# Split products in the hybrid projection and a diagonal matrix of reciprocals in attention

### What does this kernel compute?

```python
def hybrid_mixer(a_lat, a_ctx, w_in, ...):
    qa_l, ka_l, va_l, za_l, g_l, be_l, qb_l, kb_l, vb_l = split_hybrid_projection(a_lat @ w_in, ...)
    qa_c, ka_c, va_c, za_c, g_c, be_c, qb_c, kb_c, vb_c = split_hybrid_projection(a_ctx @ w_in, ...)
    _, s_fwd, s_bwd = bidirectional_delta(qa_c, ka_c, va_c, g_c, be_c, zeros, zeros, ctx_out)
    o_lat_a, _, _ = bidirectional_delta(qa_l, ka_l, va_l, g_l, be_l, s_fwd, s_bwd, True)
    k_all, v_all = concat(kb_c, rope(kb_l)), concat(vb_c, vb_l)
    o_lat_b = attend(rope(qb_l), k_all, v_all)
    return concat(delta_readout(o_lat_a, za_l), o_lat_b) @ w_out

def attend(q, k, v):
    s = q @ k.T * B_HEAD_DIM ** -0.5
    return softmax(s) @ v
```

### Which lines change?

From its second slab on the projection uses the three split products. The input's high part comes from ScalarE together with the shift, its low part from VectorE. ScalarE rounds each half slab two chunks ahead; VectorE subtracts for the first two halves, GpSimd for the other eighteen. The gate weights are split too. In attention the exponential goes straight to SBUF; instead of scaling 512 columns of probabilities, VectorE scales a 128x128 identity, and a full product with it takes the place of each transpose. One clearing on GpSimd is done in two parts.

```diff
+    def part(self, s):
+        return self.parts[:, (s - self.by_chunk) % SPLITS, :]
+
     def ready(self, i):
-        return self.split_done, self.split_slabs.index(i) + 1
+        return self.split_done, self.by_chunk + self.split_slabs.index(i) + 1
+
+    def chunk_columns(self, s, half):
+
+        i = self.split_slabs[s]
+        return [x[:, i % RING, :].rearrange("p (k n c) -> p k n c", k=KC, n=2)[:, :, half, :] for x in (self.ring, self.rest)]
+
+    def round_chunk(self, act, s, half, place):
+
+        i = self.split_slabs[s]
+        act.wait_ge(self.loaded[i % RING], 16 * (i // RING + 1))
+        act.activation(place, self.chunk_columns(s, half)[0], ACT.Identity).then_inc(self.rounded, 1)
+
+    def split_chunk(self, eng, s, half, place, handed=False):
+
+        if handed:
+            eng.wait_ge(self.split_done, 2 * s + half)
+        eng.wait_ge(self.rounded, 2 * s + half + 1)
+        whole, rest = self.chunk_columns(s, half)
+        eng.tensor_tensor(rest, whole, place.bitcast(F32), ALU.subtract).then_inc(self.split_done, 1)
+
+    def chunk_ready(self, s, half):
+        return self.split_done, 2 * s + half + 1
...
+        k.hyb.round_chunk(act, 2)
+        k.hyb.round_chunk(act, 3)
         act.wait_ge(*self.ctx_scaled[-1])
+        act.wait_ge(*self.x_scaled[-1])
         act.wait_ge(*self.biased[1])
         for c in range(KC):
-            x = self.a[:, c, 0:T]
-            act.wait_ge(*self.free(c))
-            act.activation(x, x, ACT.Identity, bias=self.mod[:, c:c + 1, 1]).then_inc(self.ctx_ready[c][0], 1)
+            act.activation(self.hi[c][:, 0:T], self.a[:, c, 0:T], ACT.Identity, bias=self.mod[:, c:c + 1, 1])
+            act.activation(self.hi[c][:, T:T2], self.a[:, c, T:T2], ACT.Identity, bias=self.mod[:, c:c + 1, 0])\
+               .then_inc(self.hi_ready[c][0], 1)
...
+        k.hyb.split_chunk(dve, 2)
+        k.hyb.split_chunk(dve, 3)
         take_part(k, dve, 0, self.shift_full, self.part_taken[1], self.biased[1])
         dve.tensor_copy(k.silu_c[:, :, 2:4], self.mod[:, 0:KC, :]).then_inc(self.shift_copied[0], 1)
         dve.wait_ge(*self.x_scaled[-1])
+        dve.wait_ge(*self.ctx_scaled[-1])
         for c in range(KC):
-            x = self.a[:, c, T:T2]
+            dve.wait_ge(*self.hi_ready[c])
             dve.wait_ge(*self.free(c))
-            dve.tensor_scalar(x, x, self.mod[:, c:c + 1, 0], None, ALU.add).then_inc(self.x_ready[c][0], 1)
+            for s in range(SEQS):
+                tokens = slice(s * T, (s + 1) * T)
+                ins = dve.scalar_tensor_tensor(self.lo[:, c, tokens], self.a[:, c, tokens], self.mod[:, c:c + 1, 1 - s],
+                                               self.hi[c][:, tokens].bitcast(F32), ALU.add, ALU.subtract)
+            ins.then_inc(self.lo_ready[c][0], 1)
...
+    def place(self, n):
+
+        k = self.k
+        late = k.raw_parts[:, :, :, :].rearrange("p a c t -> p (a c t)")[:, H_FIRST - AT_RAW:H_FIRST - AT_RAW + SLAB]
+        half = SLAB // 2
+        if n < 8:
+            flat = k.weights.parts[:, (n - 2) % 4 // 2, n % 2 * half:(n % 2 + 1) * half]
+        else:
+            flat = (k.early_parts[:, 3 * half:], late[:, 0:half], late[:, half:])[(n - 8) % 3]
+        return flat.rearrange("p (k c) -> p k c", k=KC)
+
+    def round_chunk(self, act, n):
+
+        before = n - 4 if n < 8 else n - 3
+        if 2 <= before < 8 and n < 8 or before >= 8:
+            act.wait_ge(*self.jobs[before].full)
+        self.k.weights.round_chunk(act, (n - 2) // 2, n % 2, self.place(n))
+
+    def split_chunk(self, eng, n, handed=False):
+        self.k.weights.split_chunk(eng, (n - 2) // 2, n % 2, self.place(n), handed)
...
+                rest = k.weights.next(pe)[0].rearrange("p (k c) -> p k c", k=KC)
+            if n >= 2:
+                pe.wait_ge(*k.weights.chunk_ready((n - 2) // 2, n % 2))
             out = job.ap[:, 0:tokens.stop - tokens.start]
+            columns = slice((n % 2) * P, (n % 2 + 1) * P)
             for c in range(KC):
                 if n == 0:
                     pe.wait_ge(*front.ctx_scaled[c])
                     pe.wait_ge(*front.x_scaled[c])
                 if n == 2:
-                    pe.wait_ge(*front.ctx_ready[c])
-                    pe.wait_ge(*front.x_ready[c])
-                mm = k.weights.matmul(pe, out, slab[:, c, (n % 2) * P:(n % 2 + 1) * P], self.a[:, c, tokens],
-                                      start=(c == 0), stop=(c == KC - 1))
+                    pe.wait_ge(*front.lo_ready[c])
+                if n < 2:
+                    mm = k.weights.matmul(pe, out, slab[:, c, columns], self.a[:, c, tokens], start=(c == 0),
+                                          stop=(c == KC - 1))
+                else:
+                    mm = k.weights.product(pe, out, (self.place(n)[:, c, :], rest[:, c, columns]),
+                                           (front.hi[c][:, tokens], front.lo[:, c, tokens]), c == 0, c == KC - 1)
...
+        pe.wait_ge(*self.gate_w_ready)
         for c in range(KC):
-            mm = pe.matmul(job.ap[0:rows, 0:T2], w[:, 8 * c:8 * c + rows], self.a[:, c, :],
-                           start=(c == 0), stop=(c == KC - 1))
+            w = [self.gate_w[:, i, 8 * c:8 * c + rows] for i in range(2)]
+            mm = self.k.weights.product(pe, job.ap[0:rows, 0:T2], w, (front.hi[c], front.lo[:, c, :]), c == 0, c == KC - 1)
...
+            if n == 2:
+                act.wait_ge(*k.front.late_vectors)
+                act.activation(self.gate_w[:, 0, :], k.v("hyb_g_w", 0, 2 * KC * 8), ACT.Identity)\
+                   .then_inc(self.gate_w_rounded[0], 1)
+            if 4 <= n + 2 < len(self.jobs):
+                self.round_chunk(act, n + 2)
...
-                self.score_jobs += [k.job(self.probs_ready[u]) for u in (2 * r, 2 * r + 1)]
+                self.score_jobs += [k.job(self.exp_done[u]) for u in (2 * r, 2 * r + 1)]
...
-                        mm = pe.transpose(self.turn_jobs[w].ap[:, s * P:(s + 1) * P],
-                                          self.probs[:, w % 4, s * P:(s + 1) * P], k.c("ident"))
+                        mm = pe.matmul(self.turn_jobs[w].ap[:, s * P:(s + 1) * P],
+                                       self.probs[:, w % 4, s * P:(s + 1) * P], self.scales[:, w % 4, :],
+                                       start=True, stop=True)
...
-                    act.activation(self.score_jobs[u].ap[:, :], self.score_jobs[u].ap[:, :], ACT.Exp,
+                    if u >= 4:
+                        act.wait_ge(*self.turn_jobs[u - 4].full)
+                    act.activation(self.probs[:, u % 4, :], self.score_jobs[u].ap[:, :], ACT.Exp,
...
-                    dve.tensor_scalar(self.probs[:, u % 4, :], self.score_jobs[u].ap[:, :], k.cols[:, 3, u:u + 1],
-                                      None, ALU.mult).then_inc(self.probs_ready[u][0], 1)
+                    dve.tensor_scalar(self.scales[:, u % 4, :], k.c("ident"), k.cols[:, 3, u:u + 1], None, ALU.mult)\
+                       .then_inc(self.probs_ready[u][0], 1)
...
+        for n in range(4, 17):
+            k.hyb.split_chunk(pool, n, handed=(n == 4))
         pool.wait_ge(*self.lower.l_ready[-1])
         pool.wait_ge(*self.lower.turned[-1])
         l = k.spare(W_L, MATS, P)
         for q in range(BLOCKS):
             at = self.quarter(q)
             self.copy(pool, q, self.gathered, self.near[at, :, :], l[at, :, at])
-        k.pool.link(pool.memset(self.a, 0.0))
+        k.pool.link(pool.memset(self.a[:, 0:MATS // 2, :], 0.0))
+        for n in range(17, len(k.hyb.chunks)):
+            k.hyb.split_chunk(pool, n)
...
```

More of the change, by code:

```diff
@@ L161, in __init__ @@
         self.rounded_to = self.split_to = 0
+        self.by_chunk = 0
     def reserve(self, n, split):
@@ L198, in terms @@
             s = self.split_slabs.index(i)
+            if s < self.by_chunk:
+                return self.rest[:, i % RING, :],
             pe.wait_ge(*self.ready(i))
-            return self.parts[:, s % SPLITS, :], self.rest[:, i % RING, :]
+            return self.part(s), self.rest[:, i % RING, :]
         pe.wait_ge(self.loaded[i % RING], 16 * (i // RING + 1))
         return self.ring[:, i % RING, :],
+    def part(self, s):
+        return self.parts[:, (s - self.by_chunk) % SPLITS, :]
     def ready(self, i):
-        return self.split_done, self.split_slabs.index(i) + 1
+        return self.split_done, self.by_chunk + self.split_slabs.index(i) + 1
[14 more added lines that the diff above has]
+        return self.split_done, 2 * s + half + 1
     def free(self, i):
@@ L215, in round_through @@
             act.wait_ge(self.loaded[i % RING], 16 * (i // RING + 1))
-            if s >= SPLITS:
+            if s >= self.by_chunk + SPLITS:
                 act.wait_ge(*self.free(self.split_slabs[s - SPLITS]))
@@ L220, in round_through @@
                 cols = slice(half * SLAB // 2, (half + 1) * SLAB // 2)
```

(53 more changed lines are left out.)

### What does the profiler show before the change?

The page is one execution under the profiler, slowest core; times in us unless marked ns, Lnnn a source line. Parts: engine busy times, 40 slices in busy tenths (PEclk is TensorE's granted clock), DMA queues, the critical chain, the costliest instruction groups (busy, mean ns, idle before and its releaser), DMA issues.

```text
span 2288.9 us, 41418 instructions
## 1 busy us (share of the span) xinstructions
PE 2220.6 (97%) x17332; PEld 2045.3 (89%) x17332; DVE 1618.4 (71%) x2749; ACT 1156.7 (51%) x1937; POOL 153.3 (7%) x142
## 2 busy tenths in 40 slices
PE   7999999999989999999999999999999999999998
PEld 3665889998879999999999989997779999999998
DVE  4399668655977645798557687577988557799654
ACT  3425445443365446756346564345556345957343
POOL 0013000000000000000000000015630000000000
PEclk9999999999999999999999999999999999999999
DMA  8148054555244554415554325562025554514552
GB/s 346 73 183 317 37 221 166 185 186 201 92 166 168 187 186 171 173 57 184 184 182 157 141 93 203 184 221 74 19 94 183 184 184 169 183 55 166 185 184 92
DMA packets 50873, 368.46 MB, mean 161 GB/s; under 512 B 5632, under 2 KB 5888, under 8 KB 6528
## 3 DMA queue, kind: packets, MB, share of 16 engines
q1 hardware_dynamic: 50544, 363.72, 43.2%
q10 hardware_dynamic: 144, 2.10, 0.2%
HBM read 364.75 MB, written 1.05 MB: 160 GB/s over the span
## 4 chain that ended last, share of the span: by engine, by line
PE 81%; DVE 11%; ACT 5%; issue 2%; DMA 0%; SPq 0%; DVEq 0%; POOL 0%; ACTq 0%
PE psum L263 67%; DVE weight_rest L257 2%; PE psum L4508 1%; PE psum L3069 1%; PE psum L4509 1%; ACT weight_parts L221 1%; PE psum L4530 1%; PE psum L3703 1%; PE psum L2719 1%; DVE work L2021 1%; PE psum L4544 1%; DVE work L3533 1%; DVE spare L2509 0%; DVE work L2508 0%; DMA weight_ring<-stream_dram 0%
## 5 line engine op out<-in xcount | busy, mean ns | idle before, releaser
L263 PE MATMUL psum<-input_parts,weight_parts 128*128 128x256 f32 x5184 | 933.0, 283 | 6.0 <-DVE work L1489 1.8
L263 PEld LDWEIGHTS psum<-input_parts,weight_parts 128*128 128x128 f32 x5184 | 801.0, 189 | 11.2 <-issue 5.3
L263 PE MATMUL psum<-input_parts,weight_rest 128*128 128x256 f32 x2592 | 733.6, 283 | 0.0
L257 DVE TENSOR_TENSOR weight_rest<-weight_ring,weight_parts 128x1024 fp32r<-128x1024 f32 x528 | 621.1, 1222 | 151.8 <-ACT weight_parts L221 151.3
L221 ACT ACTIVATE weight_parts<-weight_ring 128x1024 fp32r<-128x1024 f32 x540 | 538.1, 1051 | 128.2 <-PE psum L263 105.6
L263 PEld LDWEIGHTS psum<-input_parts,weight_rest 128*128 128x128 f32 x2592 | 488.9, 189 | 0.0
L263 PE MATMUL psum<-hidden_parts,weight_parts 128*128 128x256 f32 x2496 | 450.7, 283 | 2.6 <-DVE weight_rest L257 1.3
L263 PEld LDWEIGHTS psum<-hidden_parts,weight_parts 128*128 128x128 f32 x2496 | 385.1, 189 | 6.0 <-issue 3.4
L263 PE MATMUL psum<-hidden_parts,weight_rest 128*128 128x256 f32 x1248 | 352.2, 282 | 0.0
L263 PEld LDWEIGHTS psum<-hidden_parts,weight_rest 128*128 128x128 f32 x1248 | 235.0, 188 | 0.0
L1473 ACT ACTIVATE work<-psum 128x256 f32<-128x256 f32 x118 | 45.3, 384 | 352.3 <-PE psum L263 349.9
(11 more groups left out here) (532 smaller groups left out, 2855.4 us busy)
## 6 DMA issues: line engine op xcount, KB each, us to landing
weight_ring<-stream_dram SPq DMA_DIRECT2D x340, 1024.0 KB, 4.8
constants<-constants_dram SPq DMA_DIRECT2D x1, 2304.0 KB, 12.5
work<-s_bc_dram ACTq DMA_DIRECT2D x1, 2048.0 KB, 9.8
work<-ctx_dram SPq DMA_DIRECT2D x1, 1024.0 KB, 5.5
residual<-x_dram SPq DMA_DIRECT2D x1, 1024.0 KB, 7.6
work<-first_dram SPq DMA_DIRECT2D x1, 1024.0 KB, 14.9
out_dram<-residual SPq DMA_DIRECT2D x4, 256.0 KB, 2.1
vectors<-vectors_dram SPq DMA_DIRECT2D x1, 486.5 KB, 11.8
```

What stands on the lines that cost most here:

```text
L257: ins = dve.tensor_tensor(self.rest[:, i % RING, cols], self.ring[:, i % RING, cols], self.parts[:, s % SPLITS, cols].bitcast(F32), ALU.su ...
L263: mm = pe.matmul(*args, **kw)
```

### How long did it take before?

| | |
|---|---|
| median of 3 runs | 2290.29 us (2287.31 to 2292.7) |
| profiled execution | 2290.72 us, span 2288.9 us |
| TensorE busy | 2220.6 us (97%) |
| VectorE busy | 1618.4 us (71%) |
| ScalarE busy | 1156.7 us (51%) |
| GpSimd busy | 153.3 us (7%) |
| chain that ended last | TensorE 81%, VectorE 11%, ScalarE 5% |
| GpSimd, one subtraction of a split, 128x1024 | 2446 ns |
| VectorE, the same | 1222 ns |
| ScalarE, one rounding, 128x1024 | 1051 ns |

### What happened to the run time?

Change in run time: +1.4%.

The changed kernel takes 2319.78 us (median of 4 runs, 2316.31 to 2323.42) against 2289.36 us before. The ratio is 1.0135, with a 95% interval of 1.0123 to 1.0148: 30.4 us slower, where 2282 us was forecast, in a range of 2272 to 2294 us.

The account below looks back on a forecast made before the run. TensorE was taken to bound the projection's first half, with VectorE full too from about 114 us. 10 us saved, less 3 us of lost VectorE time, made 7 us: 2282 us, 8 times in 10 between 2272 and 2294.

Parts of the forecast that it names:

- TensorE saves about 19 us in the projection: Projection: twelve narrow chunks, eight wide ones and the gates save 12 x 0.6 + 9 x 1.3, about 19 us.
- VectorE's full stretch: Projection from about 114 us: VectorE 19.48 of 20 us busy, so TensorE time saved late mostly uncovers VectorE.
- the 7 us forecast: Whole kernel: 10 us counted as saved, less 3 us of lost VectorE time, makes 7 us.
- GpSimd's subtractions cost VectorE 3 us by contention: Projection: 18 half-slab subtractions of 2.4 us on GpSimd; an estimated 3 us of VectorE time lost while both work.
- VectorE waits for its evictions in the first half, so it has slack there: Projection's first half: TensorE runs nearly without a gap and VectorE waits, so TensorE time saved early moves the stage.
- The way to the other side: Projection: GpSimd's late splits hold VectorE up 1 us at each of 18 halves; no gain left, 2297 us; slower 0.15.
- The chance of 0.15 for slower: Whole kernel: chance 0.15 of being slower by over 0.2%, beside 0.64 for faster and 0.21 for within 0.2%.
- The low parts in front delay the first evictions by some 4 us, most of it behind slack: Projection's front: 16 low-part operations, 7.7 us on VectorE in place of 2.8, delay first evictions some 4 us.
- the forecast 10: Whole kernel: 10 us counted as saved, before 3 us of lost VectorE time is taken off.
- Attention gains 1 us: Attention: VectorE perhaps 8 us less, TensorE some 5 us more and nearly full there; the stage gains about 1 us.
- VectorE was to have 8 us less: Attention: VectorE loses 16 scalings of 0.75 us and gets 128-column ones instead, perhaps 8 us less.
- TensorE was to pay 5 us for full products: Attention: 64 full products at 0.22 us each in place of transposes cost TensorE some 5 us more.

### Why was the prediction wrong?

**The main cause.** Most of the 30.4 us were lost because the 18 weight subtractions of 2.4 us on GpSimd made VectorE stand still where VectorE sets the pace. With those subtractions cut from 1024 to 8 elements per partition, and the third product reading the rounded weights in place of the rest, the kernel took 2293.87 us instead of 2319.78. With 18 such subtractions of constants into an unused buffer put into the kernel before, that one rose from 2288.75 to 2308.42 us. In the trace of the changed kernel 14 of the 18 meet a VectorE operation that gets about 2 us longer. Ten of the 14 lie between 113 us and the start of attention, 20.0 us together by their excess over the normal duration (for example 2.32 us in place of 0.35, 2.20 in place of 0.19). Three lie at 55, 61 and 67 us, 2.1 us each; with the subtractions cut short VectorE's second half begins 6.3 us sooner, at 106.78 us instead of 113.08. The 14th, at 92.5 us, went into a wait that followed.

The rest of the loss is attention: with its old form put back, the changed kernel took 2311.32 us. The two parts are no exact sum: attention's form cost 8.5 us in the changed kernel, 5.6 us beside the short subtractions and 3.9 us in the kernel before. After attention the kernel was 25.4 us late; its span grew by 4 us more behind that. Of the windows of 100 us there, five show a granted clock of 0.97 or 0.98 in this trace and three show 0.98 in that of before, the others 1.00; no run singled this part out.

**TensorE saves about 19 us in the projection: sizes nearly right.** A wide chunk took 5.63 us from start to start where it had taken 6.87, which saves 1.24 us (1.3 forecast), and three narrow products came every 0.36 us (0.35 forecast). About half of the saving was to lie ahead of VectorE's full stretch; with both losses taken away VectorE's second half began 6.8 us early. But 4.8 us of this were left at the start of attention, 3.7 at its end, and the whole took 2288.31 us, 0.9998 of before (0.9989 to 1.0008). So even without the two losses the 7 us forecast were not there. Part of the lead turned into waits of VectorE, such as 3.87 us for an eviction at 122 us. How the 3.7 us shrank behind attention was not followed and stays open.

**GpSimd's subtractions cost VectorE 3 us by contention: this is the step that failed.** It was a term mis-sized by a factor of six to nine: 19.7 us where the subtractions were added alone, 26 us where they were cut short in the changed kernel. The 3 us were an estimate without a row under them. The traces show instead that a VectorE operation of the kinds listed below that meets a running GpSimd subtraction waits for its end, so one meeting costs up to the whole 2.4 us, however small the VectorE operation is. The trace of before had such a stand already, beside a clearing on GpSimd:

```profile
144.24 0.49 DVE L2019 TENSOR_SCALAR work<-work,vectors 128x512 f32<-128x512 f32 x1 [0.29 <-ACT work L1887]
...
152.26 2.48 DVE L2019 TENSOR_SCALAR work<-work,vectors 128x512 f32<-128x512 f32 x1 [2.27 <-ACT work L1887]
...
150.95 3.51 POOL L2452 MEMSET work<- 128x4096 f32 x1
```

The Trainium skill, page "SBUF — State Buffer", section "SBUF: two separate sides", calls the pair of ports that VectorE and GpSimd share an "exclusive lock", "not a bandwidth split"; by that rule, the trace agrees, with 2.20 us for 31 columns beside a subtraction and 0.22 us for 60 columns without one.

**VectorE waits for its evictions in the first half, so it has slack there: only in part.** VectorE did wait between 70 and 113 us. But from 49 us on it does four convolutions of 3.6 us each without a wait between them, and the three stands there, 6.3 us together, came through in full: the operation behind the convolutions begins at 73.89 us, and at 67.65 us with the subtractions cut short.

**The way to the other side was named, and under-priced.** The strongest case for slower was 1 us lost at each of 18 subtractions, 2297 us. It was 2 us at 13 of them. The chance of 0.15 for slower was too low for a mechanism that could be read from rows of before.

**The low parts in front delay the first evictions by some 4 us, most of it behind slack: size right, slack not shown.** The first eviction of the projection starts at 48.34 us instead of 44.82, 3.5 us later. No run took this delay away, so it may be a part of what the lead of 6.8 us lacks to the forecast 10.

**Attention gains 1 us: wrong in sign.** Two terms went into it. VectorE was to have 8 us less; but its new scalings read SBUF, where the old ones read PSUM, and in the kernel before with attention's change alone they took 0.65 us on average (0.29 us with GpSimd idle, up to 1.92 beside its copies and clearings). The old ones kept 0.75 us beside the same copies and clearings. TensorE was to pay 5 us for full products; they take 1.98 us for eight where transposes took 1.03, which over eight rounds is 7.6 us where 5 were counted. The change in attention alone made the kernel 3.9 us slower (2294.00 against 2290.09). With the scaling moved to ScalarE it took 2292.96 us, which is no clear difference by the times; by single traces 3.5 of the 5.8 us lost within attention stay, with the full products on TensorE and the scalings that ScalarE took over. In the changed kernel attention lost 8.3 us; with its old form there it was still 1.8 us longer than before. Half of a GpSimd clearing has moved into that stage; no run took it out alone.

**What the granted clock did.** In the projection TensorE waits for VectorE, for example 4.5 us up to 128 us for an operation of the delta rule, and behind such waits it is granted the lower level: from 83.8 to 86.8 us, behind a wait of 3.6 us, three 256-column products come every 0.64 us instead of 0.36. The windows of the trace after show it:

```profile
83.80:86.80 3.00, 3.00 (x16) 3.00 (x15) 0.91 (x2) 2.94 (x8) 2.40 (x1) 0.50 0.00 0
120.00:140.00 20.00, 14.82 (x110) 12.69 (x114) 18.76 (x50) 6.52 (x11) 4.75 (x2) 0.91 0.38 157
140.00:160.00 20.00, 15.62 (x86) 11.68 (x79) 18.41 (x45) 6.36 (x10) 8.49 (x6) 0.83 0.39 158
180.00:210.00 30.00, 14.45 (x122) 10.13 (x121) 26.23 (x57) 9.97 (x23) 1.73 (x1) 0.72 0.33 125
```

The columns are length, busy PE, PEld, DVE, ACT and POOL, then the granted clock. 0.50 is the 1.2 GHz level, 1.00 is 2.4 GHz. VectorE is busy for 18.76 and 18.41 us of 20 in the second and third, TensorE for 14.82 and 15.62, so TensorE is the one that waits; the last row is the start of attention, with 14.45 us of 30. The lower clock is not the main cause: with the subtractions cut short the granted clock between 120 and 180 us rose only from 0.91 to 0.94, where it had been 1.00 before, and the kernel was 26 us faster. From 40 to 260 us the mean granted clock was 0.99 before, 0.92 in the changed kernel, 0.96 with the subtractions cut short and 0.95 with subtractions added to the kernel before. So a part of the loss may have passed through the clock, as a consequence of the stands; how much was not singled out.

### What carries over to other kernels?

An idle GpSimd is not free room beside a busy VectorE: before work is moved there, count how many VectorE operations that take their data from SBUF will meet it, and price each meeting at the length of the GpSimd operation, not at a share of it. Look for VectorE's gaps stretch by stretch: 6.3 us of this loss arose in a half of the stage that had been taken for slack. A stand counts as busy time of VectorE in the profile, so look for one form whose duration varies: the same operation at 0.35 and at 2.32 us. When a product replaces a transpose, or an operand moves from PSUM to SBUF, cost the new form from a row of its own, and find which engine is full in that stage first.

### What did the runs show of the hardware that was not expected?

- The length of a stand doesn't depend on the size of VectorE's operation. Beside a subtraction of 2.4 us an operation on 31 columns took 2.20 and 2.34 us, one on 256 columns 2.32, one on 192 columns 2.54 us. Apart from operations queued right behind one that stood, all that stood took their data from SBUF. Not all that do stand: in the kernel before, operations on one column (128x1) kept 0.15 us beside GpSimd's clearings and copies in attention.
- VectorE operations that read PSUM ran at their usual duration beside GpSimd: with subtractions added to the kernel before, four scalings of 128x128 out of PSUM took 1.12 us beside a subtraction and 1.11 us without one, and in the kernel before the scalings of 128x512 out of PSUM at 205.86 and 216.53 us took 0.75 us beside a clearing and a copy, as elsewhere.
- What GpSimd does matters too. Beside a clearing, which has no input, VectorE's low-part operations with two operands of 128x256 out of SBUF kept their pace (changed kernel: twelve in 4.84 us from 41.61 us on, beside a clearing from 44.31 to 45.26 us, and the next four in 1.67 us), and one of 128x16 kept its 0.17 us (kernel before, 207.85 us); the latter took 1.94 us beside a copy (changed kernel, 227.30 us). A one-operand scaling of 128x512 took 2.48 us beside a clearing.
- A GpSimd subtraction of 8 elements per partition took 0.22 us, and the convolution beside two of them kept its 0.35 and 2.05 us.
- A full float32 product of 128x128 takes 0.25 us to the next start, more than half of the 0.43 us of a 256-column one; a transposing one takes 0.13 us.
